# Layout in memory of modulation blocks, cached values and the attention's operands, in a two-layer trunk kernel

## The diff under test

Layer 0's gate weights and layer 1's modulation weights come from the host in blocks, each with one run per partition; the cached values come with their column of ones in place. Queries lie beside gates and keys beside values, in device memory and on chip, tile by tile; one load brings a pair. The projection weights that lay in one tensor `W0B` are split so that the pairs are contiguous. Queries of a tile are now loaded only when the gates' slot is free too.

```diff
-    cvv = din("cvv", [512, 512])
+    cvv = din("cvv", [128, 4 * 520])
...
-    w_ada = [din("w_ada_0", [1024, 3072]), din("w_ada_1", [1024, 3072])]
+    w_ada_0 = din("w_ada_0", [1024, 2048])
+    w_gate_0 = din("w_gate_0", [8, 128, 1024])
+    w_mod_1 = din("w_mod_1", [12, 128, 2048])
...
-    sQ = nc.dram_tensor("sQ", [128, TTOT // 128, 4, 128], BF16).ap()
-    sK = nc.dram_tensor("sK", [128, TTOT // 128, 4, 128], BF16).ap()
-    sV = nc.dram_tensor("sV", [27, 128, 520], BF16).ap().rearrange("j p f -> p j f")
-    sGB = nc.dram_tensor("sGB", [128, TTOT // 128, 4, 128], BF16).ap()
+    sQG = nc.dram_tensor("sQG", [TTOT // 128, 128, 1024], BF16).ap().rearrange("j p f -> p j f")
+    sKV = nc.dram_tensor("sKV", [TTOT // 128, 128, 1032], BF16).ap().rearrange("j p f -> p j f")
...
         def load_queries(n):
             stored(n, 0)
-            sp.dma_start(out=QT[:, n % 4, :, :], in_=sQ[:, n, :, :]).then_inc(*qg_in[n % 4].landed(n, "q"))
-
-        def load_gates(n):
-            sp.dma_start(out=SGB[:, n % 4, :, :], in_=sGB[:, n, :, :]).then_inc(*gb_in[n % 4].landed(n))
+            sp.dma_start(out=QG[:, n % 4, :], in_=sQG[:, n, :]).then_inc(*qg_in[n % 4].landed(n))
 
         def load_keys(j):
             stored(j, 1)
-            sp.dma_start(out=KW[:, j % 8, :, :], in_=sK[:, j, :, :]).then_inc(*kv_in[j % 8].landed(j, "k"))
-            sp.dma_start(out=VW[:, j % 8, :, :].rearrange("p h d -> p (h d)"), in_=sV[:, j, :]).then_inc(*kv_in[j % 8].landed(j, "v"))
+            sp.dma_start(out=KVW[:, j % 8, :], in_=sKV[:, j, :]).then_inc(*kv_in[j % 8].landed(j))
...
                     sp.wait_ge(*av_mm.of(n - 4, 3))
+                    sp.wait_ge(*za_done.of(n - 4))
                     load_queries(n)
-                    sp.wait_ge(*za_done.of(n - 4))
-                    load_gates(n)
...
-            pool.dma_start(out=WAQ[m % 2][:], in_=wav[0][:, :, 2048 + m * 128:2176 + m * 128]).then_inc(*waq_in[m % 2].landed(m))
+            pool.dma_start(out=WAQ[m % 2][:], in_=w_gate_0[m].rearrange("p (k n) -> p k n", k=8)).then_inc(*waq_in[m % 2].landed(m))
...
-                    dst = sQ if q == 0 else sK
-                    pool.dma_start(out=dst[:, g0:g0 + N // 128, :, :], in_=QKT[n % 3][:, 0:N // 128, :, :]).then_inc(*store_qk[n % 3].landed(n))
+                    dst = sQG if q == 0 else sKV
+                    pool.dma_start(out=dst[:, g0:g0 + N // 128, 0:512],
+                                   in_=QKT[n % 3][:, 0:N // 128, :, :].rearrange("p j c t -> p j (c t)")).then_inc(*store_qk[n % 3].landed(n))
...
-        pool.wait_ge(*cvo_done.of("CV"))
-        for j in range(4):
-            pool.dma_start(out=CV[:, j, :, 0:64], in_=cvv[j * 128:(j + 1) * 128, :].rearrange("p (h d) -> p h d", h=8)
-                           ).then_inc(*cv_in.landed(j))
+        pool.wait_ge(*phase_a_dve.of("end"))
+        pool.dma_start(out=CV[:].rearrange("p j h d -> p (j h d)"), in_=cvv).then_inc(*cv_in.landed("CV"))
 
         def mod1_load(m):
-            what, j = MODS1[m]
-            col = (2048 if what == "g" else 0) + j * 256
-            pool.dma_start(out=WAR1[m % 3], in_=wav[1][:, :, col:col + 256]).then_inc(*war_in[m % 3].landed(m))
+            pool.dma_start(out=WAR1[m % 3], in_=w_mod_1[m].rearrange("p (k n) -> p k n", k=8)).then_inc(*war_in[m % 3].landed(m))
```

More of the change, by code:

```diff
@@ L444, in build_program @@
     ea = ExitStack()
-    W0B = sb(ea, "W0B", [8, 2048], BF16)
+    WQ, WK = sb(ea, "WQ", [8, 512], BF16), sb(ea, "WK", [8, 512], BF16)
+    WVG = sb(ea, "WVG", [8, 1024], BF16)
+    W0B = [WQ[:], WK[:], WVG[:, :, 0:512], WVG[:, :, 512:1024]]
     SCB = sb(ea, "SCB", [16, 128], BF16)
@@ L477, in build_program @@
     sb(eb, "OLDW", [8, 2048], BF16)
[L478 to L483, removed]
+    QG = WQ[:].rearrange("p a b -> p (a b)").rearrange("p (j f) -> p j f", j=4)
+    QT = QG[:, :, 0:512].rearrange("p j (c t) -> p j c t", c=4)
+    SGB = QG[:, :, 512:1024].rearrange("p j (c t) -> p j c t", c=4)
+    CK = WK[:, 0:4, :]
+    WO0 = WVG[:]
+    KVW = sb(eb, "KVW", [8, 1032], BF16)
+    KW = KVW[:, :, 0:512].rearrange("p j (c t) -> p j c t", c=4)
+    VW = KVW[:, :, 512:1032].rearrange("p j (h d) -> p j h d", h=8)
     PT = [sb(eb, f"PT{i}", [2, 9, 128], BF16) for i in range(3)]
@@ L489, in build_program @@
     YA = [sb(eb, f"YA{i}", [512], BF16) for i in range(2)]
-    ZA = [sb(eb, "ZA0", [4, 512], BF16)[:], PWZ[:, 2048:4096].rearrange("p (a b) -> p a b", a=4), W0B[:, 4:8, 512:1024]]
+    ZA = [sb(eb, "ZA0", [4, 512], BF16)[:], PWZ[:, 2048:4096].rearrange("p (a b) -> p a b", a=4), WK[:, 4:8, :]]
     XR = [XY[:, i * 1024:(i + 1) * 1024] for i in range(2)]
@@ L582, in build_program @@
     w0v = w_in_0.rearrange("(k p) n -> p k n", p=128)
-    wav = [w.rearrange("(k p) n -> p k n", p=128) for w in w_ada]
-    ck_in, cv_in, cvo_done, wo0_in, fl_in = (sem(n) for n in ("ck_in", "cv_in", "cvo_done", "wo0_in", "fl_in"))
+    wav = w_ada_0.rearrange("(k p) n -> p k n", p=128)
+    ck_in, cv_in, wo0_in, fl_in = (sem(n) for n in ("ck_in", "cv_in", "wo0_in", "fl_in"))
     eb_in = sem("eb_in")
@@ L592, in build_program @@
     qg_in = [later(f"qg_in{i}", o) for i, o in enumerate(x_in)]
-    gb_in = [later(f"gb_in{i}", o) for i, o in enumerate(tp_in[0:4])]
     kv_in = [later(f"kv_in{i}", o) for i, o in enumerate(uw_in + store_h + store_u[0:2])]
@@ L673, in sp_program @@
         for c in range(4):
-            sp.dma_start(out=FA[:, 2 * c:2 * c + 2, :], in_=wav[0][:, 2 * c:2 * c + 2, 1024:2048]).then_inc(*fa_in[c].landed("scale", c))
+            sp.dma_start(out=FA[:, 2 * c:2 * c + 2, :], in_=wav[:, 2 * c:2 * c + 2, 1024:2048]).then_inc(*fa_in[c].landed("scale", c))
         for c in range(4):
-            sp.dma_start(out=FB[:, 2 * c:2 * c + 2, :], in_=wav[0][:, 2 * c:2 * c + 2, 0:1024]).then_inc(*fb_in[c].landed("shift", c))
+            sp.dma_start(out=FB[:, 2 * c:2 * c + 2, :], in_=wav[:, 2 * c:2 * c + 2, 0:1024]).then_inc(*fb_in[c].landed("shift", c))
         for c in range(4):
@@ L821, in pool_program @@
                 pool.wait_ge(*u_done.of(gt_a(s, 0)))
-                pool.dma_start(out=W0B[:, :, g * 512:(g + 1) * 512], in_=w0v[:, :, 1536 + g * 512:2048 + g * 512]).then_inc(*w0b_in.landed(g))
+                pool.dma_start(out=W0B[g], in_=w0v[:, :, 1536 + g * 512:2048 + g * 512]).then_inc(*w0b_in.landed(g))
                 if s == 4:
@@ L845, in pool_program @@
                     pool.wait_ge(*v_done.of(s, nt - 1))
-                    pool.dma_start(out=sV[:, g0:g0 + nt, :],
+                    pool.dma_start(out=sKV[:, g0:g0 + nt, 512:1032],
                                    in_=VST[i % 2][:, 0:nt, :, :].rearrange("p j h d -> p j (h d)")).then_inc(*store_v[i % 2].landed(s))
@@ L849, in pool_program @@
                     pool.wait_ge(*gb_done.of(s, 3))
-                    pool.dma_start(out=sGB[:, g0:g0 + N // 128, :, :], in_=GBT[i % 2][:, 0:N // 128, :, :]).then_inc(*store_gb[i % 2].landed(s))
+                    pool.dma_start(out=sQG[:, g0:g0 + N // 128, 512:1024],
+                                   in_=GBT[i % 2][:, 0:N // 128, :, :].rearrange("p j c t -> p j (c t)")).then_inc(*store_gb[i % 2].landed(s))
                     if s == A2[-1]:
@@ L857, in pool_program @@
                     pool.wait_ge(*qk_done.of(s, 4 * q + 3))
-                    dst = sQ if q == 0 else sK
-                    pool.dma_start(out=dst[:, g0:g0 + N // 128, :, :], in_=QKT[n % 3][:, 0:N // 128, :, :]).then_inc(*store_qk[n % 3].landed(n))
+                    dst = sQG if q == 0 else sKV
+                    pool.dma_start(out=dst[:, g0:g0 + N // 128, 0:512],
+                                   in_=QKT[n % 3][:, 0:N // 128, :, :].rearrange("p j c t -> p j (c t)")).then_inc(*store_qk[n % 3].landed(n))
         pool.wait_ge(*mm_a.of(*last_a2(A2[-1])))
         pool.dma_start(out=CK, in_=ckT.rearrange("(c p) k -> p c k", p=128)).then_inc(*ck_in.landed("CK"))
-        pool.wait_ge(*cvo_done.of("CV"))
-        for j in range(4):
-            pool.dma_start(out=CV[:, j, :, 0:64], in_=cvv[j * 128:(j + 1) * 128, :].rearrange("p (h d) -> p h d", h=8)
-                           ).then_inc(*cv_in.landed(j))
+        pool.wait_ge(*phase_a_dve.of("end"))
+        pool.dma_start(out=CV[:].rearrange("p j h d -> p (j h d)"), in_=cvv).then_inc(*cv_in.landed("CV"))
         def mod1_load(m):
-            what, j = MODS1[m]
-            col = (2048 if what == "g" else 0) + j * 256
-            pool.dma_start(out=WAR1[m % 3], in_=wav[1][:, :, col:col + 256]).then_inc(*war_in[m % 3].landed(m))
+            pool.dma_start(out=WAR1[m % 3], in_=w_mod_1[m].rearrange("p (k n) -> p k n", k=8)).then_inc(*war_in[m % 3].landed(m))
         w1v = w_in_1.rearrange("(k p) n -> p k n", p=128)
         wutv = w_uT.rearrange("(k p) n -> p k n", p=128)
-        pool.wait_ge(*phase_a_dve.of("end"))
         for m in range(3):
@@ L1048, in pe_program @@
                 N = width(kind, s, i)
```

(24 more changed lines are left out.)

## The computation

```python
def ada_modulate(x, cond, norm_g, w_ada, b_ada):
    m = jax.nn.silu(cond) @ w_ada + b_ada
    shift, scale, gate = jnp.split(m, 3, axis=-1)
    h = rms_norm(x, norm_g) * (1.0 + scale[:, None, :]) + shift[:, None, :]
    return h, gate[:, None, :]
...
def even_projections(h, w_in, q_norm, k_norm):
    bsz, L, _ = h.shape
    a, b, ga, q, k, v, gb = jnp.split(h @ w_in, SPLITS_EVEN, axis=-1)
    q = rms_norm(q.reshape(bsz, L, NA_HEADS, HEAD_DIM), q_norm)
    k = rms_norm(k.reshape(bsz, L, NA_HEADS, HEAD_DIM), k_norm)
...
def even_output(y_conv, ga, y_att, gb, w_out):
    bsz, L = y_conv.shape[0], y_conv.shape[1]
    z = jnp.concatenate([y_conv * jax.nn.silu(ga),
                         y_att.reshape(bsz, L, D_ATT) * jax.nn.silu(gb)], axis=-1)
    return z @ w_out
```

## Where the time went without the edit

| what | before |
|---|---|
| median of 3 runs | 1127.9 us (1122.66 to 1128.74) |
| profiled execution | 1128.88 us, span of the slowest core 1126.9 us |
| TensorE, VectorE, ScalarE busy | 953.2, 530.1, 577.2 us |
| DMA packets, bytes | 94875, 182.14 MB |
| packets under 512 B, under 2 KB | 19560, 58616 |
| 500 to 547 us: TensorE busy, granted clock, DMA share | 18.28 us, 0.66, 1.16 |
| 547 to 690 us: the same | 124.45 us, 0.93, 0.87 |

### Its profile

How to read it: one execution, slowest core, us unless ns; L and a number is a source line. 1 busy time by engine, 2 the same in 40 slices (tenths; PEclk the granted TensorE clock), 3 DMA queues, 4 the chain that set the end, 5 groups by cost and what they waited for, 6 DMA issues and landing times.

```text
span 1126.9 us, 22539 instructions; the slowest of 8 cores (1102.7 to 1126.9 us)
## 1 busy us (share of the span) xinstructions
PE 953.2 (85%) x8048; PEld 493.7 (44%) x8048; DVE 530.1 (47%) x922; ACT 577.2 (51%) x887; POOL 83.1 (7%) x125
## 2 busy tenths in 40 slices
PE   0499999888999869674688996899799999999997
PEld 0344454544555434332245543445444545445453
DVE  2543443233454875432355644566521535253447
ACT  2166765551626375773367775678635543517130
POOL 2010000000111111002001020000000000000001
PEclk9999999998999999995899998899989999999999
DMA  9988992897995584269969979463275031230203
GB/s 265 326 274 186 201 200 71 218 272 239 239 225 136 124 220 90 98 126 220 236 180 183 191 147 226 146 221 113 76 219 99 22 129 75 76 139 11 95 19 131
DMA packets 94875, 182.14 MB, mean 162 GB/s; under 512 B 19560, under 2 KB 58616, under 8 KB 93360
## 3 DMA queue, kind: packets, MB, share of 16 engines
q1 hardware_dynamic: 50416, 126.05, 37.3%
q0 software_dynamic: 44352, 54.66, 24.5%
HBM read 152.04 MB, written 52.46 MB: 181 GB/s over the span
## 4 chain that ended last, share of the span: by engine, by line
PE 63%; DMA 15%; DVE 7%; ACT 7%; issue 5%; SPq 3%; DVEq 0%; ACTq 0%; POOLq 0%
PE psd L1065 11%; PE psd L1055 10%; PE psd L1236 7%; PE psb L1170 7%; PE psd L1206 6%; PE psd L1122 4%; PE psd L1195 4%; DMA XY<-xs 3%; PE psd L1141 3%; PE psb L991 2%; DMA WAR<-sW 2%; DMA KV<-ebias 2%; DMA FB<-w_ada 2%; DVE BNS L1621 2%; DMA YR<-sY 1%
## 5 line engine op out<-in xcount | busy, mean ns | idle before, releaser
L1409 ACT ACTIVATE PT<-psd 128x768 bf16<-128x768 f32 (+1 forms) x236 | 178.3, 774 | 101.5 <-PE psd L1122 99.4
L1055 PE MATMUL psd<-HT,W0B 128*128 128x512 bf16 (+2 forms) x672 | 151.1, 372 | 1.8 <-DVE KV L1603 1.2
L1055 PEld LDWEIGHTS psd<-HT,W0B 128*128 128x128 bf16 x672 | 62.8, 101 | 66.3 <-issue 9.6
L1236 PE MATMUL psd<-WO,ZGA 128*128 128x512 bf16 x384 | 84.8, 379 | 0.0
L1591 DVE SCALAR_TENSOR_TENSOR QKT<-psd,PRM,TMP 128x512 bf16<-128x512 f32 (+2 forms) x56 | 39.9, 713 | 83.4 <-ACT TMP L1357 83.4
L1170 PE MATMUL psb<-W0B,ZGA 128*128 128x512 bf16 x200 | 64.7, 413 | 16.5 <-DVE XY L1716 8.2
L1065 PE MATMUL psd<-WAR,HT 128*128 128x512 bf16 x352 | 77.1, 379 | 1.8 <-DVE REG L1552 1.3
L1122 PE MATMUL psd<-W0B,KW 64*128 64x128 bf16 x792 | 52.8, 228 | 26.2 <-DMA W0B<-sQ 21.0
L1065 PE MATMUL psd<-W0B,HT 128*128 128x512 bf16 x280 | 65.9, 387 | 2.8 <-DVE KV L1603 2.8
L1716 DVE TENSOR_TENSOR XY<-psb,G 128x512 f32<-128x512 f32 x50 | 34.5, 690 | 70.8 <-PE psb L1170 70.5
L1346 ACT ACTIVATE SQ<-psd 128x512 bf16<-128x512 f32 (+2 forms) x56 | 31.3, 560 | 70.5 <-PE psd L1055 68.3
(11 more groups left out here) (175 smaller groups left out, 1631.1 us busy)
## 6 DMA issues: line engine op xcount, KB each, us to landing
WAR<-sW SPq DMA_DIRECT2D x34, 480.0 KB, 7.8
sY<-XY SPq DMA_DIRECT2D x25, 512.0 KB, 3.1
REG<-xs SPq DMA_DIRECT2D x19, 512.0 KB, 7.7
XY<-xs SPq DMA_DIRECT2D x17, 512.0 KB, 5.8
YR<-sY SPq DMA_DIRECT2D x16, 512.0 KB, 6.7
KV<-ebias SPq DMA_DIRECT2D x8, 832.0 KB, 7.2
REG<-w_ada POOLq DMA_DIRECT2D x12, 512.0 KB, 8.7
ys<-YR POOLq DMA_DIRECT2D x12, 512.0 KB, 2.9
```

The source lines that it names most:

```text
L1055: mm = pe.matmul(ps[:, :N], lhsT=w[:, k, col:col + 128], rhs=hT[:, k, :N], start=(k == 0), stop=(k == 7))
L1236: mm = pe.matmul(ps[:, :], lhsT=Z1[s % 2][:, k, jj * 128:(jj + 1) * 128], rhs=WO1[:, k, n * 512:(n + 1) * 512], start=(k == 0), stop=(k == 7))
L1409: act.activation(out=pt[:, :, 3 * gi:3 * gi + k, :].rearrange("p h a b -> p h (a b)"), in_=bank_s.tile(*lab)[:, :, :k * 128], func=AF.Exp) ...
```

## Forecast, written ahead of the run

At the seam between projections and attention, TensorE was taken to be bound only by loads. About 7 us off the third query wait and 3 to 4 off the first two gave 1127.9 - 11 = 1117 us, range 1106 to 1128.

## Timing with the edit

Slower: a run takes 0.68% more time than it did.

The changed kernel takes 1134.94 us (median of 19 runs, 1131.24 to 1191.3) against 1127.42 us (19 runs): a ratio of 1.0068, with a 95% interval of 1.0049 to 1.0086. It is slower by 0.7%, and it was forecast faster. The profiled execution took 1140.65 us; the span of its slowest core is 1138.8 us. The high ends of the two series are executions in which one half of the chip ran at a lower clock; the ratio leaves them out.

What follows compares the result with a forecast made beforehand.

Steps and rivals of the forecast that it cites:

- Elsewhere than at the seam nothing is saved or lost: Outside the seam between projections and attention: no listed TensorE wait is on a load the change touches, so savings there count zero.
- The residual load would fall to its median: At the seam, tile 0's residual load falls from 11.88 us to about 5.8; with the next query load, about 7 us saved.
- the third wait for queries: TensorE's last wait for queries at the seam, put down to load queue order; about 7 of 8.6 us to be saved.
- The way to the other side: At the seam, long modulation runs hold the engines against short attention loads; third wait doubles by 8.6 us, 1136 us; slower: 0.12.
- The first two waits: TensorE's earlier waits for queries at the seam: half as many issues and longer runs save 3 to 4 of 12.4 us.
- Gate blocks and stores worth nothing: Outside the seam, savings on loads are worth nothing; stores in 1 KB runs have nothing on TensorE waiting, so count zero.

## Afterwards

### Why the prediction was wrong

The kernel was forecast to fall from 1127.9 to 1117 us, and it took 1134.94 us. The main cause of the slower time is two costs that outweigh what the change gains. First, an array lost a third of its columns, and the loads that open the kernel became slow. Secondly, long runs on one DMA queue slowed the short loads of another at the seam between projections and attention. With the rows of layer 0's scale and shift weights 12 KB apart again, and nothing else, the ratio to the kernel before falls from 1.0068 to 1.0012. With the long runs of layer 1's modulation weights and of the cached values undone as well it falls to 0.9912 (0.9877 to 0.9947). The rest of the change, the pairs of loads, their stores and the gate blocks, is thus worth 0.9%, about 10 us, and the two costs 0.6% and 1.0%, together about 18 us. Each of these ratios is known to some 0.3%, and the last was measured on another chip than the second.

**Elsewhere than at the seam nothing is saved or lost: missed at the start.** The forecast looked at the loads that the change rewrites, and took the scale and shift loads for untouched, as their lines, bytes and 4 KB runs are the same. But splitting the gate weights off cut the array from 3072 to 2048 columns, so that its rows moved from 12 to 8 KB apart. With the DMA engines fully busy in both, core 7 moved 263 GB/s from 10 to 30 us instead of 312. The first matmul came at 35.4 us instead of 30.0 on the mean of the cores, and the first stage ended 10 us later. With rows 12 KB apart the first matmul came at 30.8 us, 16 KB apart at 30.7 us, 8448 bytes apart at 32.3 us. The Trainium skill (DMA: Bandwidth & Descriptors, Latency and other measured facts) reports copies between tensors in device memory that are slow at row pitches of 2 to 8 MiB, powers of two, and, at 4 MiB, fast again with 4 KiB more to a row. Here 16 KB was fast and 8448 bytes still partly slow, so a power of two isn't what decides at this size. What does stays open.

**The residual load would fall to its median: wrong in sign.** The forecast read the 11.88 us of that load as crowding by short runs, and held that long runs would take it down to 5.8 us and so save 7 us. It rose to 19.6 us on the mean of the cores (11.3 before), and the third wait for queries, which hangs on it, from 6.9 to 14.2 us. The bytes of GpSimd's queue didn't change; the size of its pieces did. In core 7's packet records from 516 to 540 us, the modulation weights went from packets of 512 bytes, 72 ns on the mean, to 4096 bytes, 256 ns, and the cached values from 128 bytes, 31 ns, to 4160 bytes, 379 ns. The packets of the residual load kept their 172 ns (median). While the residual load was under way, GpSimd's queue moved 118 GB/s instead of 63, and SyncE's queue 73 instead of 146 (by bytes as written, mean of the cores). With the modulation weights in short runs again it was 97 against 98 GB/s, with the cached values in short runs too 69 against 122. The Trainium skill (DMA: Bandwidth & Descriptors, Queues, rings and completion order) says that a DMA engine goes round its queues a packet at a time; the trace is in line with that, for the queue whose pieces grew longer went from 30 to 62% of the bytes moved. In which order an engine took the packets was not read. The modulation weights alone put back to short runs brought the load to 14.7 us, and the cached values too to 11.2 us, its length before the change.

**The way to the other side was named, with nearly the right size.** The forecast's strongest contrary case was that long modulation runs hold the engines and the third wait doubles, by 8.6 us, to 1136 us. The third wait did double, by 7.3 us on the mean of the cores. (The 8.6 us, taken for the third wait before, were the first wait of that core; its third took 8.4 us.) The cached values had their part in it as well as the modulation runs. That the time of 1134.94 us came near 1136 is luck, for the start's loss went on top and the gains below came off. The case should have had more than a 0.12 chance: the packet sizes of both queues can be read off the diff.

**The first two waits: right.** Fewer issues and longer runs were to take 3 to 4 us off them, of 12.4 us. On the profiled slowest cores they went from 12.5 to 8.9 us, on the mean of the cores from 11.0 to 7.6, a gain of 3.4 us. They stayed at 6.9 to 8.3 us in every other run. Which part of the change gave this was not tried apart.

**Gate blocks and stores worth nothing: missed, to the good.** From the end of the first stage to the first scores the cores took 305.9 us instead of 312.4. The wait of TensorE for the first convolution weights, 6.8 us on the slowest core before and 3.2 us on the mean of the cores, fell to 0.6 us on the mean. The gate blocks landed in 6.6 us instead of 8.5, the stores of values and gates in 7.5 and 7.8 us instead of 12.0 and 12.3; of the stores in 1 KB runs, that of keys took 5.4 us (5.8 before), that of queries 7.5 (6.3 before). With the rows 12 or 16 KB apart and nothing else put back, the stretch took 308.9 and 308.6 us, and 306.4 us with the modulation runs of layer 1 short as well. So 4 to 6 us stay with the start put right. Whether the gate blocks or the stores brought them was not tried apart.

What stays open: from the first scores to the last the cores took 287.9 us instead of 281.2. The third wait for queries ended 34.0 us after the first scores instead of 29.1, which is 4.9 of these 6.7 us; the other 1.8 us lie behind it. With the long runs undone that wait ended 30.8 us after the first scores, and the stretch still took 285.3 us, in a profile from another chip. The rest of the attention is not explained.

### What to carry to other kernels

A split that takes columns out of an array moves the rows of all who still read it: look at the loads whose lines the diff doesn't show, and leave the old pitch until the GB/s of that stretch say otherwise. Longer runs here gave more bytes to the queue that has them, and cost the short loads of another queue that ran beside it; before lengthening runs, see who waits at that time, and move background loads away from a seam where everything waits for loads. Where two loads stand one behind the other, price their sum: with layer 1's weights in short runs again one got 4.9 us shorter, and the wait only 1.2 us.

### What the runs showed of the hardware

Reads of 4 KB out of rows that stand 8 KB apart ran at 263 GB/s with the DMA engines fully busy, against 306 GB/s at 12 KB and 304 GB/s at 16 KB (core 7, 10 to 30 us). At 8448 bytes it was 298 GB/s in that stretch, and the end of the stage was still 4.8 us later than at 12 KB. The median packet took 159 ns in all of them, and only the tail grew, at 8 KB to 504 ns at the 90th percentile on core 3, from 326 ns before the change. Two queues that loaded at once shared 190 to 210 GB/s, and GpSimd's part went with the length of its pieces: 63 and 69 GB/s with all of them short, 97 with the cached values long, 118 with all long. In how far the slow reads hang on eight cores reading at once was not tried.
